# Counting the chosen experts by accumulating products, and selecting a second couple's rows on chip

### Which function is being tuned?

```python
def moe(h, router_w, router_b, w1, w3, w2):
    N = h.shape[0]
    scores = jax.nn.sigmoid((h @ router_w).astype(jnp.float32))
    sel = (scores + router_b.astype(jnp.float32)).reshape(N, N_GROUPS, EXP_PER_GROUP)
    group_score = lax.top_k(sel, TOP_K)[0].sum(axis=-1)
    g_idx = jnp.argmax(group_score, axis=-1)
    sel_in = jnp.take_along_axis(sel, g_idx[:, None, None], axis=1)[:, 0]
    _, local = lax.top_k(sel_in, TOP_K)
    e_idx = g_idx[:, None] * EXP_PER_GROUP + local
    w = jnp.take_along_axis(scores, e_idx, axis=-1)
    w = w / w.sum(axis=-1, keepdims=True)
    comb = (jax.nn.one_hot(e_idx, N_EXPERTS, dtype=jnp.float32) * w[..., None]).sum(axis=1).astype(h.dtype)
    y = jnp.zeros_like(h)
    for e in range(N_EXPERTS):
        y = y + comb[:, e:e + 1] * ((jax.nn.silu(h @ w1[e]) * (h @ w3[e])) @ w2[e])
    return y
```

### What was edited?

Four things change. The sums over the blocks before are accumulated by TensorE in PSUM (six products instead of two in the first mixture, four instead of two in the second), so VectorE's adds and a memset go, and its places are read straight from PSUM, ahead of two copies. The filler behind these products is one product instead of five and four. Each block's comparison is announced on its own, and the selecting products wait for each; in the first mixture the first expert's gate waits for each half of the rows on its own. In the second mixture the second couple's rows are selected on chip like the first's, so loading rows back begins with the third couple, and the late place is refilled at index PLACES - 1 + 8 instead of + 4.

```diff
--- before.py
+++ after.py
@@ -576,7 +576,7 @@
             BLOCKS += [(kind, e + i, half) for kind in ("gate", "up", "out") for half in range(2) for i in range(2)]
         INDEX = {b: i for i, b in enumerate(BLOCKS)}
         EARLY = 6
-        LATE = PLACES - 1 + 4
+        LATE = PLACES - 1 + 8
 
         def block_before(i):
 
@@ -648,6 +648,7 @@
 
         TOKEN_BLOCKS = (2, 3, 0, 1)
         COUPLES = EXPERTS // 2
+        ON_CHIP = 2
         SUMS = [(0, 0), (1, 0), (0, 1), (1, 1)]
         BEHIND_GATE = {3: (0, 1)}
         BEHIND_UP = {1: (2, 3)}
@@ -1415,19 +1416,22 @@
                     last.then_inc(half_used, 1)
                     used_up(kind, p, 0, (half_used, halves_used[0]))
 
-                def rows_selected(q):
+                def rows_selected(p, q):
 
                     b = claim("turn")
                     for j in range(4):
                         c = (4 * q + j) * P
-                        last = chain(b[:, j * P:(j + 1) * P],
-                                     [(h_tok[:, t, c:c + P], pick_first[:, t, :]) for t in range(NB)])
+                        for t in range(NB):
+                            if q + j == 0:
+                                pe.wait_ge(selection_ready, NB * p + t + 1)
+                            last = pe.matmul(b[:, j * P:(j + 1) * P], h_tok[:, t, c:c + P], pick_first[:, NB * p + t, :],
+                                             start=(t == 0), stop=(t == NB - 1))
                     last.then_inc(filled["turn"], 1)
-                    mark["rows", 0, q] = use["turn"]
+                    mark["rows", p, q] = use["turn"]
 
                 def rows_turned(p, q):
 
-                    pe.wait_ge(couple_loaded, 16 * p)
+                    pe.wait_ge(couple_loaded, 16 * (p - ON_CHIP + 1))
                     b = claim("turn")
                     for j in range(4):
                         c = (4 * q + j) * P
@@ -1504,18 +1508,18 @@
                                   ).then_inc(filled[f], 1)
                         mark["comb", p, c] = use[f]
 
-                pe.wait_ge(selection_ready, 1)
                 got("proj", h_tok_done)
                 got("turn", turn_done)
                 for q in range(2):
-                    rows_selected(q)
+                    rows_selected(0, q)
                 for p in range(COUPLES):
                     hidden("gate", p, "proj", BEHIND_GATE if p else {})
                     hidden("up", p, "score", BEHIND_UP if p else {})
                     if p + 1 < COUPLES:
-                        rows_turned(p + 1, 0)
+                        next_rows = rows_selected if p + 1 < ON_CHIP else rows_turned
+                        next_rows(p + 1, 0)
                         act_turned(p)
-                        rows_turned(p + 1, 1)
+                        next_rows(p + 1, 1)
                         pick_turned(p)
                     else:
                         pick_turned(p)
@@ -1579,9 +1583,14 @@
                 b = claim("score")
                 ne = n // P * EXPERTS
                 chosen = spread[:, 0:n // P, :].rearrange("p b e -> p (b e)")
-                chain(b[:, 0:ne], [(cst("before"), chosen)])
-                chain(b[:, ne:2 * ne], [(cst("ones"), chosen)]).then_inc(filled["score"], 1)
-                at_work_beside(5 if l == 0 else 4)
+                pe.matmul(b[:, EXPERTS:ne + EXPERTS], cst("ones"), chosen, start=True, stop=False)
+                pe.matmul(b[:, 0:EXPERTS], cst("before"), chosen[:, 0:EXPERTS], start=False, stop=False)
+                pe.matmul(b[:, EXPERTS:ne], cst("before"), chosen[:, EXPERTS:ne], start=False, stop=False)
+                for t in range(2, n // P + 1):
+                    last = pe.matmul(b[:, t * EXPERTS:ne + EXPERTS], cst("ones"), chosen[:, 0:ne + EXPERTS - t * EXPERTS],
+                                     start=False, stop=(t == n // P))
+                last.then_inc(filled["score"], 1)
+                at_work_beside(1)
                 if l == 1:
                     last_experts()
                     return
@@ -1609,15 +1618,17 @@
 
                 def first_rows():
 
-                    pe.wait_ge(first_ready, l + 1)
                     got("proj", p0)
                     got("turn", t0)
                     for q in range(2):
                         b = bank["turn"][(t0 + q) % 2]
                         for j in range(4):
                             c = (4 * q + j) * P
-                            last = chain(b[:, j * cap:(j + 1) * cap],
-                                         [(h_tok[:, t, c:c + P], pick_first[:, t, 0:cap]) for t in range(n // P)])
+                            for t in range(n // P):
+                                if q + j == 0:
+                                    pe.wait_ge(first_ready, t + 1)
+                                last = pe.matmul(b[:, j * cap:(j + 1) * cap], h_tok[:, t, c:c + P], pick_first[:, t, 0:cap],
+                                                 start=(t == 0), stop=(t == n // P - 1))
                         last.then_inc(filled["turn"], 1)
 
                 def rows_turned(e):
@@ -1633,11 +1644,13 @@
                                 last = pe.transpose(*turned)
                         last.then_inc(filled["turn"], 1)
 
-                def hidden(e, f, c, ahead=False):
+                def hidden(e, f, c, ahead=False, rows=None):
 
                     b = bank[f][m[f] % 2]
                     for q in range(2):
                         w = weights_of(e, c + q, ahead)
+                        if rows is not None:
+                            pe.wait_ge(drained["turn"], rows + q)
                         for k in range(4):
                             last = strips(b, HID[l], lambda p0, lo, ns: xg_t[:, 4 * q + k, lo:lo + ns],
                                           lambda w0, wn: w[:, k, w0:w0 + wn],
@@ -1680,7 +1693,7 @@
                                 last.then_inc(filled["outp"], 1)
 
                 first_rows()
-                gate(0)
+                hidden(0, "proj", 0, rows=t0 + 1)
                 got("score", s0)
                 hidden(0, "score", 2)
                 act_turned(0)
@@ -2243,10 +2256,10 @@
                     act.activation(last_act, b[:, :], ACT.Silu).then_inc(drained["proj"], 1)
                     if p == 0:
                         act.wait_ge(scattered, 32 * (T2 // P + NB))
-                        rows_load(1)
+                        rows_load(ON_CHIP)
                     if p + 1 < COUPLES:
                         rows_in(p + 1)
-                    if p + 2 < COUPLES:
+                    if ON_CHIP < p + 2 < COUPLES:
                         rows_load(p + 2)
                     b = filled_bank("turn", mark["pick", p])
                     act.activation(pick_t, b[:, 0:S], ACT.Copy).then_inc(drained["turn"], 1)
@@ -2991,28 +3004,26 @@
                 m = moe[l]
                 p0, s0, t0, o0 = m["proj"], m["score"], m["turn"], m["outp"]
                 b = take("score")
-                in_block = lambda t: b[:, (nb + t) * EXPERTS:(nb + t + 1) * EXPERTS]
-                step(dve.memset(wk[:, 0, :], 0.0))
-                for t in range(1, nb):
-                    step(dve.tensor_tensor(wk[:, t, :], wk[:, t - 1, :], in_block(t - 1), ALU.add))
-                step(dve.tensor_tensor(count, wk[:, nb - 1, :], in_block(nb - 1), ALU.add))
-                dve.tensor_tensor(wk, wk, b[:, 0:nb * EXPERTS].rearrange("p (b e) -> p b e", b=nb), ALU.add
-                                  ).then_inc(drained["score"], 1)
-                dve.wait_ge(drained["score"], use["score"])
+                before_it = b[:, 0:nb * EXPERTS].rearrange("p (b e) -> p b e", b=nb)
 
                 if l == 0:
-                    step(dve.scalar_tensor_tensor(out=first_place[:, 0:nb], in0=wk[:, :, 0], scalar=1.0, in1=sp[:, :, 0],
+                    step(dve.scalar_tensor_tensor(out=first_place[:, 0:nb], in0=before_it[:, :, 0], scalar=1.0, in1=sp[:, :, 0],
                                                   op0=ALU.add, op1=ALU.mult))
                     for t in range(nb):
-                        ins = dve.tensor_scalar(pick_first[:, t, :], cst("slot"), first_place[:, t:t + 1], None, ALU.is_equal)
-                    ins.then_inc(first_ready, 1)
+                        dve.tensor_scalar(pick_first[:, t, :], cst("slot"), first_place[:, t:t + 1], None, ALU.is_equal
+                                          ).then_inc(first_ready, 1)
                 else:
-                    step(dve.scalar_tensor_tensor(out=place_of, in0=wk, scalar=1.0, in1=sp, op0=ALU.add, op1=ALU.mult))
-                    for t in range(NB):
-                        for i in range(2):
-                            ins = dve.tensor_scalar(pick_first[:, t, i * CAP[1]:(i + 1) * CAP[1]], cst("slot")[:, 0:CAP[1]],
-                                                    place_of[:, t, i:i + 1], None, ALU.is_equal)
-                    ins.then_inc(selection_ready, 1)
```

(13 more changed lines are left out.)

### What does the profiler show before the change?

One profiled execution on the slowest core, in us unless ns is written; L12 is line 12 of the kernel. 1 busy time (PEld: TensorE's weight loads), 2 busy tenths in 40 slices (PEclk: granted clock), 3 DMA queues, 4 the chain that ended last, 5 costly groups with the idle time before them and its releaser, 6 DMA issues.

```text
span 1480.8 us, 25078 instructions
## 1 busy us (share of the span) xinstructions
PE 1423.0 (96%) x10503; PEld 962.8 (65%) x10503; DVE 515.0 (35%) x1277; ACT 342.2 (23%) x782; POOL 121.3 (8%) x170
## 2 busy tenths in 40 slices
PE   7999999999899999999989999999899898899998
PEld 5887778876645667555458999999665685333332
DVE  1715416254454166165161111111065524122222
ACT  2322312224221132253140000001151424000000
POOL 0310100101410000220001000000211001000000
PEclk9999999999999999999999999999999999999999
DMA  9573944738957210649228899999784144999995
GB/s 292 160 244 98 309 140 129 229 114 280 278 180 256 86 58 29 229 143 344 91 113 298 317 399 401 401 401 400 264 319 168 58 178 178 411 421 420 420 421 233
DMA packets 174501, 366.83 MB, mean 248 GB/s; under 512 B 20461, under 2 KB 138984, under 8 KB 149712
## 3 DMA queue, kind: packets, MB, share of 16 engines
q1 hardware_dynamic: 157568, 323.23, 60.5%
q0 software_dynamic: 9872, 28.81, 6.0%
q10 hardware_dynamic: 6976, 13.59, 2.5%
HBM read 345.20 MB, written 20.40 MB: 247 GB/s over the span
## 4 chain that ended last, share of the span: by engine, by line
PE 84%; DVE 6%; ACT 4%; DMA 4%; issue 1%; POOL 1%; ACTq 0%; POOLq 0%; SPq 0%; DVEq 0%
PE ps_proj L701 28%; PE ps_outp L701 7%; PE ps_score L1393 6%; PE ps_outp L1393 6%; PE ps_proj L1393 6%; PE ps_outp L1485 4%; PE ps_score L1448 3%; PE ps_proj L1448 3%; PE ps_outp L1306 3%; PE ps_outp L1503 2%; PE ps_proj L820 1%; PE ps_score L870 1%; PE ps_proj L939 1%; PE ps_proj L1212 1%; DMA ring<-in_w_in 1%
## 5 line engine op out<-in xcount | busy, mean ns | idle before, releaser
L701 PE MATMUL ps_proj<-h_t,ring 128*128 128x256 f32 (+1 forms) x1168 | 315.1, 427 | 6.8 <-ACT h_t L2037 2.3
L701 PEld LDWEIGHTS ps_proj<-h_t,ring 128*128 128x128 f32 x1168 | 219.7, 190 | 94.9 <-issue 66.8
L701 PE MATMUL ps_proj<-ring,h_t 128*128 128x256 f32 x448 | 100.2, 381 | 0.5 <-ACT arena L2356 0.5
L701 PEld LDWEIGHTS ps_proj<-ring,h_t 128*128 128x128 f32 x448 | 84.2, 190 | 15.0 <-issue 4.1
L1847 ACT ACTIVATE arena<-ps_proj 128x512 f32<-128x512 f32 (+3 forms) x62 | 35.0, 567 | 237.5 <-PE ps_proj L701 217.5
L1393 PE MATMUL ps_proj<-ring,arena 128*32 128x128 f32 (+1 forms) x1440 | 81.9, 379 | 1.4 <-DVE arena L3059 1.4
L1393 PEld LDWEIGHTS ps_proj<-ring,arena 128*32 128x32 f32 x1440 | 80.9, 110 | 2.9 <-DVE arena L3059 1.8
L1393 PE MATMUL ps_outp<-ring,arena 128*32 128x384 f32 (+2 forms) x1200 | 81.2, 423 | 1.3 <-DVE arena L3071 1.3
L1393 PE MATMUL ps_score<-ring,arena 128*32 128x128 f32 (+1 forms) x1440 | 81.8, 380 | 0.0
L1393 PEld LDWEIGHTS ps_score<-ring,arena 128*32 128x32 f32 x1440 | 77.9, 110 | 2.3 <-issue 2.3
L1393 PEld LDWEIGHTS ps_outp<-ring,arena 128*32 128x32 f32 x1200 | 62.3, 110 | 15.0 <-DVE arena L3071 1.8
(11 more groups left out here) (438 smaller groups left out, 2067.6 us busy)
## 6 DMA issues: line engine op xcount, KB each, us to landing
ring<-in_exp_w SPq DMA_DIRECT2D x78, 1024.0 KB, 10.2
ring<-in_ada_w SPq DMA_DIRECT2D x48, 1024.0 KB, 6.5
ring<-in_output_blocks SPq DMA_DIRECT2D x42, 1024.0 KB, 10.7
ring<-in_w_in SPq DMA_DIRECT2D x30, 1024.0 KB, 6.7
arena<-in_exp_w SPq DMA_DIRECT2D x23, 1024.0 KB, 15.4
ring<-in_even_w_in SPq DMA_DIRECT2D x12, 1024.0 KB, 6.9
arena<-in_output_blocks SPq DMA_DIRECT2D x10, 1024.0 KB, 21.8
ring<-in_w_out SPq DMA_DIRECT2D x8, 1024.0 KB, 9.4
```

The costliest lines, as they stand in the source:

```text
L701: last = pe.matmul(out, w, a, start=(i == 0), stop=(i == len(pairs) - 1))
```

### How long did it take before?

| | us |
|---|---|
| median of 3 runs | 1482.99 (1481.72 to 1483.54) |
| the profiled execution | 1482.44, its span 1480.8 |
| TensorE busy | 1423.0 (96% of the span) |
| VectorE busy | 515.0 (35%) |
| ScalarE busy | 342.2 (23%) |
| GpSimd busy | 121.3 (8%) |

### Faster or slower?

The edit saved 0.57% of the run time.

The kernel takes 1473.59 us (median of 6 runs, 1472.61 to 1476.87) against 1481.17 us for the kernel before (6 runs, 1480.09 to 1483.54): a ratio of 0.9943, 95% interval 0.9929 to 0.9957 (the quotient of the two medians is 0.9949, inside it). The profiled execution takes 1473.31 us, its span is 1471.7 us.

A forecast was written before the change was run, and what follows sets the result against it. The prediction took TensorE to pace the first mixture's experts and the queues' bytes to set the second mixture's time. Its terms, 2.5 + 0.6 = 3.1 us, gave 1479.8 us, range 1477.3 to 1482.0.

The forecast's parts named there:

- the first term: First mixture's routing: a shorter chain and less filler start the selection and gate sooner; 2.5 us credited.
- the second: Second mixture: 0.5 MB of rows no longer loaded (1.2 us) against a scatter starting about 0.8 us later; 0.6 us credited.
- The step that failed: Second mixture: little gain reaches the end, since queues at 1.01 share and 420 GB/s make bytes set the time.
- The second mixture's shorter routing: Second mixture: eight filler passes become two, four product passes more; selection starts 2 us earlier, little reaching the end.
- the earlier selection: First mixture: with more products but less filler, the first rows are selected near 767.1, about 2.2 us earlier.
- a wait that goes: First mixture: the gate's first half no longer waits for the second copy (0.65 us idle); about 0.5 us back.
- the cap: First mixture: the second expert's rows, scattered no earlier than before, may limit the 2.5 us; no size given.
- the filler set the start and not VectorE's adds: First mixture: ten filler passes of 4.51 us, not VectorE, set when the first rows' selection starts.
- The later scatter: Second mixture: the scatter starts about 0.8 us later, behind four more comparisons and four more passes.
- The prediction's way to a slower kernel: Second mixture: late place refilled later leaves queues no free place for about 5 us; 1487 us; slower by over 0.2%: 0.07.

### Why the prediction missed

The prediction was 1479.8 us, 3.1 us under the time before that it knew (1482.99 us, from which 3.1 us make 1479.9): 2.5 us from the first mixture's routing and 0.6 us from the second mixture. Measured were 7.6 us by the medians and 8.4 us by the ratio. The direction was right, and so was the size of the first term (2.5 us); the second was mis-sized by a factor of over seven (4.5 us).

**The step that failed** is the sentence that little of the second mixture's gain reaches the end, because "from there the queues run at a share of 1.01 and 420 GB/s until the last weights, so bytes set the time". The queues do run full, but the row behind that sentence does not show that TensorE waits for them: in the same 50 us TensorE was busy for 49.20 us. The program fetches the weights up to 19 blocks ahead of TensorE and asks for one whenever a place is free, so the queues are busy without anyone waiting. In the kernel before TensorE waited for no weight block from 1246 us to the end. When half of every weight block from the 33rd on was left out, the queues fell from 421 to 238 GB/s and the time did not move (ratio to the kernel before 0.9949, with the change and all of its weights 0.9943). TensorE took 27.25 us for a couple there and 27.26 us in the kernel before. A couple's weights and rows, 13.1 MB, would take 31 us at 420 GB/s (an estimate), so the lead is eaten up slowly; but it was not gone by the end: the last weights came in 19.1 us before the span's end in the kernel before, 15.5 us with the change. A microsecond that TensorE gains in this stage therefore reaches the end as long as the lead lasts: 4.4 us were gained by the end of the first couple's work, and 4.5 us at the end of the span.

**The main cause of the measured outcome**: in the second mixture TensorE no longer stands still for rows that go to HBM and back. It waited 4.40 us for the second couple's rows, and its granted clock was at 0.50 behind that wait, so that the next products took longer too (four transposes took 1.12 us; at a granted clock of 1.00 they took 0.60 to 0.66 us). With the second couple selected on chip alone, and everything else as before, the kernel took 1479.88 us, ratio 0.9976 (0.9962 to 0.9989), and the second mixture 230.9 us instead of 234.5 us. That is 3.6 of the 4.5 us that the second mixture gives with the whole change. The prediction had seen the wait, and gave its removal almost no credit.

**The second mixture's shorter routing** was counted as nearly nothing, and by itself it is worse than that. With the second couple's rows loaded again and the shorter routing kept, the kernel took as long as before (ratio 1.0005), because the second mixture then took 238.6 us. The wait for the rows had grown from 4.40 to 10.76 us. The reason is in the queues, in four runs in which the same scatter of 2 MB met the weights at different moments:

| weights asked for, us behind the scatter's start | scatter, us | TensorE's wait for the rows, us |
|---|---|---|
| 4.9 (kernel before) | 11.5 | 4.40 |
| 3.5 (kernel before, one filler product) | 14.2 | 8.60 |
| 3.0 (the change, second couple loaded) | 16.2 | 10.76 |
| behind its end (the same, weights held back) | 8.3 | 1.71 |

The runs in which the second couple is selected on chip fit in: with the filler put back, with the selection alone and with the whole change, the weights were asked for 4.7, 4.3 and 2.3 us behind the scatter's start, and the scatter took 11.6, 14.0 and 16.9 us. The last line of the table is the proof: with the weights held back until the scatter was over, and nothing else changed from the line above it, the kernel took 1475.40 us, ratio 0.9943, as much as the change gains. So selecting the second couple on chip works because it takes most of the scatter out of TensorE's way. The Trainium skill says in "DMA: Bandwidth & Descriptors", section "Queues, rings and completion order", that a DMA engine serves by turns the queues that have work for it. The four lines agree with that: weights that nobody waits for take their turns from the scatter.

**The first mixture** came out as forecast. Its gate starts 3.1 us sooner after the counting products (9.65 us instead of 12.78 us); the prediction had 2.2 us for the earlier selection and 0.5 us for a wait that goes. As it also said, the second expert's rows cap it: they are waited for 0.60 us, and 2.5 us are left. That this is just the 2.5 us of the forecast is in part luck, since the start gained 0.4 us more than was summed and the cap, which had no price, took it back. That the filler set the start and not VectorE's adds holds for the change: with the filler put back, the gate starts 12.94 us after the products. But the filler could not simply have gone. With one filler product in the kernel before (one execution), TensorE idled 1.47 us ahead of the selection, its granted clock fell to 0.50 (1.2 GHz), and the selection took 10.47 us instead of 7.28 us, so that the gate started 14.16 us after the counting products. With the shorter chain it can go: in the kernel after the change no idle time stands before the selection, and the granted clock is 1.00 there. The Trainium skill puts it so, in "TensorE: Matmul & The Clock Gate", section "Part 1: The HAM clock gate": "the default state is throttled, and activity releases the throttle." The trace agrees: 0.50 in the windows behind the idle time, 1.00 from 775 us on.

**The later scatter** of the second mixture was priced at 0.8 us in the prediction: it starts 6.95 us after the first counting product instead of 6.33 us, 0.6 us later. This costs TensorE little: ScalarE waits for the scatter's end before it copies the second couple's rows, and TensorE idles 1.28 us for those copies. Holding the weights back behind the scatter in this kernel too, which no run tried, might give some of that back. The wait is part of why only about 0.9 us of the second mixture's 2 us of earlier start are left at the end beside the second couple's 3.6 us.

**The prediction's way to a slower kernel**, a stall of the queues because the late place is refilled later, did not happen: from 1252 us until the last weights the queues stay at a share of 0.98 to 1.04.

### What carries over to other kernels?

A queue that runs full is not yet what a stage waits for. Look at how long the last bytes are in before the last work ends, and whether the compute engine ever waits for a load; if it does not, its own waits count in full, however busy the queues are. Where a transfer that the compute engine needs soon shares the queues with a prefetch it needs late, hold the prefetch back: one wait was worth as much here as a selection on chip. And before a filler goes, see that the work behind it is ready at that moment, since an idle stretch and the lower clock behind it can cost more than the filler did (14.16 us to the gate against 12.78 us here, in one execution).

### What did the runs show of the hardware that was not expected?

The same scatter of 2 MB took 8.3 us alone on the queues and 11.5 to 16.9 us beside weight loads, the longer the sooner the weights were asked for behind its start, while the queues moved hardly more in all: 375 GB/s in the window of the scatter alone (1252 to 1256 us), 290 and then 391 GB/s in those of the one that took 16.2 us (1252 to 1256 and 1256 to 1262 us). An idle time of 1.47 us, behind a stretch with only small products and one filler product, was followed by a granted clock of 0.50 to 0.52 over some 6 us (in one execution); an idle time of 1.71 us behind TensorE's full products, with the weights held back, left it at 1.00.
